# The first attention's output projection as whole fp32 products

## The chip, the cores and the metric

One core of a Trainium2 chip runs the whole kernel. The metric is the device time of one execution in microseconds (us). The engines of the core are called as in the profile: PE (TensorE), DVE (VectorE), ACT (ScalarE), POOL (GpSimd), and SP, whose only work here is to issue transfers.

## The reference, cut to what matters

The kernel computes two transformer blocks for 256 tokens and 1024 features. The change lies in the first mixer of the first block, an attention with 8 heads, and what follows it:

```python
o = causal_softmax_attention(q, k, v, (DN + DR) ** -0.5)      # 8 heads, 256 tokens, 128 features each
y = merge_heads(o) @ w_o                                       # 256x1024 @ 1024x1024, fp32
...
x = layer_norm(DEEPNORM_ALPHA * x + mod[:, 2] * y, ln_g[i, 0], ln_b[i, 0])
hin = x * (1.0 + mod[:, 4]) + mod[:, 3]
y = conv_ffn(hin, ...)
```

`mod` is a product of a conditioning vector with a 1024x6144 matrix; its parts are needed as gate, scale and shift.

## The kernel before, in words

**Two ways to multiply.** Most products are split. A unit of weights (128 rows by 1024 numbers) lands in `raw` as fp32; ACT writes a rounded copy `w_hi` (`ahead`, L1199), DVE writes the rest `w_lo` = `raw` - `w_hi` (`ahead`, L1730), and PE makes three products in the fast format fp32r: `token_product` (L592 to L594) adds high x high, high x low and low x high. The left side (here `o_hi`, `o_lo`) is split in the same way. The other way is the whole product: PE takes fp32 numbers as they are, straight from `raw`. The input projections of the first attention are made so (L911, L967, L996, L1000); the profile counts two matmul records for each of them.

**Rings.** `raw` holds three chunks of two units (2 x 512 KB). The weights come in a fixed list of chunks: for this place the four chunks of `mla_o` (units kt = 0, 1; 2, 3; 4, 5; 6, 7), then the first feed-forward network's `ffa` 0, `ffb` 0, `ffa` 1, `ffb` 1, `ffo` 0. A chunk's transfer waits in `free_chunk` on SP until the chunk three places before it has left `raw`. `split0` is the first unit that is split: chunks before it are left when PE has used them (`w_used`), chunks from it on when DVE has made their low parts (`w_lo_ready`). `w_hi` and `w_lo` hold six units.

**The attention loop.** It runs over t = -1 to 9, one head a step, on all engines at once. PE: scores of head t+1 (L749, L752), transposes of head t-1's probabilities (L768), the output of head t-2 into one bank (L782, L784), then `mla_beside(t)`: the rest of the input projection (t = 0, 1), the fold of modulation group 1 (t = 3), and at t = 4 to 8 the row units kt = 0 to 4 of the output projection (`row_unit`, 4 blocks of 128 tokens x 512 columns). ACT: exponential, scaling of the probabilities, copies out of the banks, and `ahead` for one unit a step, by the table `beside_units["mla"]`. DVE: the row maxima (L1980, L1982), reciprocals (L2001), its `ahead` for one unit, `o_lo` (L2005), and `modulate`, which adds one 128-row slice of `mod`'s matrix at a time (L1759, L1762) from two slots of `modraw` that POOL's queue fills (L517). The output bank is single: PE may write head h only when head h-1 has been taken out of it, here when `o_lo` is there (`o_ready`).

**The end of the projection.** `out_projection` folds modulation group 2 (L684), then takes the last three units (kt = 5, 6, 7) block by block. Each block that is done raises `acc_done`; the three `w_used` of these units come with the last block. DVE adds the blocks to `x` (`block_sum`, L1823, L1827); ACT makes the squares of the layer norm (L1222), the roots (L1238) and half of the normed rows (L1244). PE fills gaps with `keep_busy` products (L691), turns the rows (L737), ACT evicts them (L1261), and the feed-forward network starts (L609).

**ACT's program between attention and norm** is, in this order: the transfers of the norm's gain and offset rows, a table load, `ahead(last_unit[0] + TAIL)`, that is the high parts up to the third unit behind `mla_o` (the first unit of `ffb` 0), and `layer_norm(0)`.

Of the kernel before, what the change touches and what calls it, by code (L numbers as in the profile page):

```python
# [16 lines left out]
P = 128  # L17
# [190 lines left out]
def build(nc, w, consts, out):  # L208
# [34 lines left out]
    with ExitStack() as ctx:  # L243
# [148 lines left out]
        def raw_unit(u):  # L392
# [16 lines left out]
        split0 = unit0("mla_o", 0)  # L409

        beside_units = {
            "mla": {t: split0 + t + 1 - AHEAD for t in range(-1, 9)},
# [161 lines left out]
        def _(pe):  # L574
# [113 lines left out]
            def keep_busy(count):  # L688

                for _ in range(count):  # L690
                    pe.matmul(bank[0][:, 0:S], o_hi[:, 0:P], tiles(o_hi, 0, 1), start=True, stop=True,  # L691
                              skip_group_check=True)

            def norm_turns(n):
# [4 lines left out]
                keep_busy(5)  # L699
                pe.wait_ge(sem("acc_read"), 4 * p + 3)  # L700
                keep_busy(5)
                pe.wait_ge(sem("acc_read"), 4 * p + 4)
                keep_busy(5)
# [19 lines left out]
                for t in range(2):  # L723
                    if t:
                        pe.wait_ge(stage("offset_ready", n), 2 * order(n) + 2)
                        keep_busy(5)
                        pe.wait_ge(stage("rooted", n), 2 * order(n) + 2)
                        keep_busy(5)
# [27 lines left out]
            def attention(kind, scores, value, pair, beside):  # L756

                h0 = HEAD[kind]
                for t in range(HEADS + 2):
# [12 lines left out]
                    if t >= 2:  # L772
                        h = t - 2
                        g = h0 + h
                        pe.wait_ge(sem("probT_ready"), g + 1)
                        if pair and h >= 2 and h % 2 == 0:
                            pe.wait_ge(sem("pair_read"), outs0[kind] + h // 2)
                        if not pair and h:
                            pe.wait_ge(sem("o_ready"), g)
                        dst = bank[3][:, 0:S]  # L780
                        pt = head_cols(probT, g % 2)
                        pe.matmul(dst, value(h, 0), pt[:, 0:S], start=not (pair and h % 2), stop=False,  # L782
                                  skip_group_check=True)
# [8 lines left out]
            heads = {"mla_o": [kt + 1 for kt in range(KT)], "moba_o": [8 + kt + 1 for kt in range(KT)],  # L792
                     "attn_o": [16 + kt // 2 + 1 for kt in range(KT)],
                     "lru_o": [20 + kt // 2 + 1 for kt in range(KT)]}
# [7 lines left out]

            def row_unit(name, kt):

                u = unit0(name, 0) + kt
                start_unit(u)
                pe.wait_ge(sem("o_ready"), heads[name][kt])
                for t, h in BLOCKS:
                    ins = row_block(u, (o_hi, o_lo), kt, t, h, kt == 0, False)
                ins.then_inc(sem("w_used"), 1)  # L810

            def out_projection(name, g=None, parts=range(4)):

                u0 = unit0(name, 0)
# [4 lines left out]
                for kt in range(KT - TAIL, KT):  # L819
                    start_unit(u0 + kt)  # L820
                    pe.wait_ge(sem("o_ready"), heads[name][kt])
                for t, h in BLOCKS:
                    for kt in range(KT - TAIL, KT):
                        ins = row_block(u0 + kt, (o_hi, o_lo), kt, t, h, False, kt == KT - 1)
# [364 lines left out]
        def _(act):  # L1189
# [126 lines left out]
            def attention(kind, pair, first, beside=lambda t: None):  # L1316
# [3 lines left out]
                for t in range(-1, HEADS + 2):  # L1320
# [392 lines left out]
        def _(dve):  # L1713
# [250 lines left out]
            def attention(kind, pair, bias_of, beside=lambda t: None, after=lambda t: None):  # L1964
                h0 = HEAD[kind]
                units = beside_units[kind]
                for t in range(-1, HEADS + 2):
# [34 lines left out]
                    if t >= 2 and not pair:  # L2002
                        o = t - 2
                        dve.wait_ge(sem("o_hi_ready"), h0 + o + 1)
# [276 lines left out]
            o_low(of, 0, 16)  # L2281

            def fgt_after(t):
# [9 lines left out]
                if t == 8:  # L2293
                    o_low(of, 1, 16)
# [4 lines left out]
            o_low(of, 2, 16)  # L2299
            o_low(of, 3, 16)  # L2300
# [99 lines left out]
            o_low(kk, 0, 20)  # L2400
            o_low(kk, 1, 20)
# [5 lines left out]
            for m in (2, 3):  # L2407
                o_low(kk, m, 20)
# [52 lines left out]
```

## Time and profile before

| | |
|---|---|
| median of 3 runs | 917.16 us (915.67 to 917.41) |
| the profiled execution | 916.04 us, of which the span of the trace is 914.2 |
| PE busy | 854.4 us (93%) |
| DVE busy | 717.6 us (78%) |
| ACT busy | 508.3 us (56%) |
| POOL busy | 86.1 us (9%) |
| mean granted clock of PE | 0.986 of full speed |
| first attention's loop | from about 76.6 to 128.3 us of the span |
| end of its projection | 137.7 us; the feed-forward network starts at 143.9 us |

Busy shares are means over stages with different limits. What the change is worth is read from the stretch between 76 and 144 us.

### The profile page before, as it was taken

What the parts mean: (1) busy time and instruction counts of PE and PEld (TensorE: products, weight loads), DVE (VectorE), ACT (ScalarE), POOL (GpSimd) and SP (SyncE); (2) the same over time, 40 slices, a digit from 0 to 9 for tenths busy, and PEclk for the clock granted to TensorE, in tenths of its full rate; (3) what the DMA queues carried; (4) which work ended last, traced back from release to release, by engine and by line L of the source; (5) the groups of instructions that cost most, each with busy time, mean ns of one, the idle gap of its engine ahead of it and who ended that gap; (6) DMA issues with size and microseconds to landing.
All of it is one profiled execution on the core that took longest, in us unless ns stands there. A gap on an engine that the chain in (4) does not pass through costs nothing.

```text
span 914.2 us, 14870 instructions
## 1 busy us (share of the span) xinstructions
PE 854.4 (93%) x5722; PEld 778.6 (85%) x5722; DVE 717.6 (78%) x1134; ACT 508.3 (56%) x877; POOL 86.1 (9%) x123
## 2 busy tenths in 40 slices
PE   3989889999999999999999999999799999998986
PEld 3767679999999989999898999999679899888875
DVE  4786878887878878789888787676778867788887
ACT  2225747445444466468473445544465767756784
POOL 2110100010000000032000022110000000000120
PEclk9999999999999999999999999999999999999989
DMA  9996674788888658986857889987445674537431
GB/s 317 365 336 225 228 263 146 231 274 283 301 318 294 231 184 283 381 324 200 310 163 266 293 241 272 275 255 243 138 148 171 213 277 161 161 129 241 139 138 47
DMA packets 124998, 216.31 MB, mean 237 GB/s; under 512 B 12507, under 2 KB 98247, under 8 KB 118784
## 3 DMA queue, kind: packets, MB, share of 16 engines
q1 hardware_dynamic: 108156, 133.48, 44.3%
q0 software_dynamic: 13808, 73.51, 23.0%
q10 hardware_dynamic: 2964, 8.37, 3.0%
q8 instruction: 46, 0.75, 0.3%
q14 instruction: 24, 0.20, 0.1%
HBM read 214.18 MB, written 1.15 MB: 236 GB/s over the span
## 4 chain that ended last, share of the span: by engine, by line
PE 40%; DVE 29%; DMA 13%; ACT 11%; issue 7%; POOL 0%; DVEq 0%; ACTq 0%; POOLq 0%
DVE w_lo L1730 7%; DMA modraw<-in_mod_w 6%; PE bank L586 6%; PE bank L587 6%; PE bank L588 6%; DMA raw<-in_ffn_w_in 5%; DVE modsum L1762 5%; PE bank L592 5%; PE bank L593 5%; PE bank L594 5%; ACT w_hi L1199 3%; DVE of L1762 3%; PE bank L691 2%; ACT kk L1261 1%; DMA raw<-in_moba_w_in 1%
## 5 line engine op out<-in xcount | busy, mean ns | idle before, releaser
L1730 DVE TENSOR_TENSOR w_lo<-raw,w_hi 128x1024 fp32r<-128x1024 f32 (+1 forms) x236 | 278.1, 1215 | 68.1 <-ACT w_hi L1199 67.6
L586 PE MATMUL bank<-h_hi,w_hi 128*128 128x256 f32 x1072 | 308.1, 287 | 8.1 <-DVE w_lo L1730 8.1
L587 PE MATMUL bank<-h_lo,w_hi 128*128 128x256 f32 x1072 | 304.7, 284 | 0.0
L588 PE MATMUL bank<-h_hi,w_lo 128*128 128x256 f32 x1072 | 304.6, 284 | 0.0
L1199 ACT ACTIVATE w_hi<-raw 128x1024 fp32r<-128x1024 f32 (+1 forms) x236 | 237.0, 1035 | 64.6 <-DMA raw<-in_moba_w_in 20.5
L586 PEld LDWEIGHTS bank<-h_hi,w_hi 128*128 128x128 f32 x1072 | 207.1, 193 | 10.6 <-issue 8.2
L587 PEld LDWEIGHTS bank<-h_lo,w_hi 128*128 128x128 f32 x1072 | 207.2, 193 | 1.3 <-issue 0.5
L588 PEld LDWEIGHTS bank<-h_hi,w_lo 128*128 128x128 f32 x1072 | 207.0, 193 | 0.0
L592 PE MATMUL bank<-w_hi,o_hi 128*128 128x512 f32 x304 | 122.2, 402 | 1.1 <-DVE o_lo L2039 0.5
L593 PE MATMUL bank<-w_lo,o_hi 128*128 128x512 f32 x304 | 119.1, 392 | 0.0
L594 PE MATMUL bank<-w_hi,o_lo 128*128 128x512 f32 x304 | 119.1, 392 | 0.0
L1762 DVE SCALAR_TENSOR_TENSOR modsum<-modraw,small,modsum 128x2048 f32<-128x2048 f32 (+1 forms) x46 | 88.8, 1930 | 8.0 <-DMA modraw<-in_mod_w 5.9
L592 PEld LDWEIGHTS bank<-w_hi,o_hi 128*128 128x128 f32 x304 | 57.5, 189 | 14.3 <-issue 2.6
L594 PEld LDWEIGHTS bank<-w_hi,o_lo 128*128 128x128 f32 x304 | 57.5, 189 | 12.5
L593 PEld LDWEIGHTS bank<-w_lo,o_hi 128*128 128x128 f32 x304 | 57.7, 190 | 11.2 <-issue 0.5
L1383 ACT ACTIVATE kk<-kk 128x512 f32<-128x512 f32 x22 | 13.9, 632 | 85.3 <-DVE kk L2032 85.3
L517 POOL DMA_DIRECT2D modraw<-in_mod_w x48 | 25.7, 535 | 355.7 <-DVE modsum L1762 137.7
L517 POOL DMA_DIRECT2D modraw<-in_ada_w x32 | 17.5, 548 | 377.7 <-DVE modsum L1762 198.5
L1762 DVE SCALAR_TENSOR_TENSOR of<-modraw,small,of 128x2048 f32<-128x2048 f32 (+1 forms) x21 | 41.9, 1995 | 3.2 <-issue 0.8
L1389 ACT ACTIVATE o_hi<-kk 128x512 fp32r<-128x512 f32 x22 | 13.9, 632 | 44.9 <-DVE kk L2036 44.9
L1378 ACT ACTIVATE kk<-bank,cols 128x256 f32<-128x256 f32 x44 | 22.4, 558 | 24.6 <-PE bank L588 24.6
L2039 DVE TENSOR_TENSOR o_lo<-kk,o_hi 128x512 fp32r<-128x512 f32 x22 | 15.2, 693 | 16.7 <-ACT o_hi L1389 16.7
(320 smaller groups left out, 1268.5 us busy)
## 6 DMA issues: line engine op xcount, KB each, us to landing
raw<-in_ffn_w_in SPq DMA_DIRECT2D x88, 512.0 KB, 6.5
modraw<-in_mod_w POOLq DMA_DIRECT2D x32, 1024.0 KB, 6.9
raw<-in_ffn_w_out SPq DMA_DIRECT2D x44, 512.0 KB, 7.7
modraw<-in_ada_w POOLq DMA_DIRECT2D x16, 1024.0 KB, 5.4
raw<-in_attn_w_in SPq DMA_DIRECT2D x26, 512.0 KB, 5.5
raw<-in_moba_w_in SPq DMA_DIRECT2D x24, 512.0 KB, 9.0
modraw<-in_mod_w POOLq DMA_DIRECT2D x20, 512.0 KB, 5.3
modraw<-in_ada_w POOLq DMA_DIRECT2D x16, 512.0 KB, 4.7
```

The costliest lines, as they stand in the source:

```text
L517: pool.dma_start(modraw[:, slot, at:at + src.shape[1]], src).then_inc(sem(f"mod_in{slot}"), 16)
L586: pe.matmul(dst, cut(hi(u)), a_hi, start=first, stop=False, skip_group_check=True)
L587: pe.matmul(dst, cut(hi(u)), a_lo, start=False, stop=False, skip_group_check=True)
L588: return pe.matmul(dst, cut(lo(u)), a_hi, start=False, stop=last, skip_group_check=True)
L592: pe.matmul(dst, a_hi, cut(hi(u)), start=first, stop=False, skip_group_check=True)
L593: pe.matmul(dst, a_hi, cut(lo(u)), start=False, stop=False, skip_group_check=True)
L594: return pe.matmul(dst, a_lo, cut(hi(u)), start=False, stop=last, skip_group_check=True)
L691: pe.matmul(bank[0][:, 0:S], o_hi[:, 0:P], tiles(o_hi, 0, 1), start=True, stop=True, skip_group_check=True)
L1199: act.activation(hi(v), raw_unit(v), ACT.Copy).then_inc(sem("w_hi_ready"), 1)
L1378: act.activation(tiles(conv, s, s + 1), bank[0][:, t * S:(t + 1) * S], ACT.Identity, bias=cb[:, f:f + 1], scale=w2[:, 2 * FT + f:2 * FT + ...
L1730: dve.tensor_tensor(lo(v), raw_unit(v), hi(v).bitcast(F32), ALU.subtract).then_inc(sem("w_lo_ready"), 1)
L1762: ins = dve.scalar_tensor_tensor(acc, src, ck, acc, ALU.mult, ALU.add)
```

## The change

The four chunks of `mla_o` are no longer split: `split0` moves behind them, and `beside_units["mla"]` is empty. PE multiplies in whole fp32, from `raw` and from an fp32 copy of each head's output that ACT writes into `qz` (the queries' tile, whose head h is no longer needed). DVE's `o_lo` is gone for this attention, and the wait for the output bank is on ACT's copy (`o_full`). `keep_busy` of the first norm multiplies the identity (128x128 fp32), since `o_hi` holds nothing yet. The counts of later waits are lowered to match.

```diff
-        split0 = unit0("mla_o", 0)
+        split0 = unit0("mla_o", 3) + 2

         beside_units = {
-            "mla": {t: split0 + t + 1 - AHEAD for t in range(-1, 9)},
+            "mla": {},
...
-            def keep_busy(count):
+            def keep_busy(count, heads=True):
                 for _ in range(count):
+                    if not heads:
+                        pe.matmul(bank[0][:, 0:P], ident, ident, start=True, stop=True, skip_group_check=True)
+                        continue
...
-                        if not pair and h:
-                            pe.wait_ge(sem("o_ready"), g)
+                        if kind == "mla" and h:
+                            pe.wait_ge(sem("o_full"), h)
+                        if kind == "moba" and h:
+                            pe.wait_ge(sem("o_ready"), h)
...
+            def start_row(name, kt):
+
+                u = unit0(name, 0) + kt
+                if name == "mla_o":
+                    start_whole(u)
+                    pe.wait_ge(sem("o_full"), kt + 1)
+                else:
+                    start_unit(u)
+                    pe.wait_ge(sem("o_ready"), heads[name][kt])
+
+            def head_block(name, kt, t, h):
+
+                u = unit0(name, 0) + kt
+                if name == "mla_o":
+                    return pe.matmul(bank[4 + 2 * t + h][:, :], tiles(qz, kt, kt + 1)[:, t * P:(t + 1) * P],
+                                     raw_unit(u)[:, 512 * h:512 * h + 512], start=kt == 0, stop=kt == KT - 1,
+                                     skip_group_check=True)
+                return row_block(u, (o_hi, o_lo), kt, t, h, kt == 0, kt == KT - 1)
...
                         if not pair:
                             act.wait_ge(sem("head_out"), h0 + h + 1)
-                            act.activation(tiles(o_hi, h, h + 1), bank[3][:, 0:S], ACT.Copy).then_inc(
-                                sem("o_hi_ready"), 1)
+                            if kind == "mla":
+                                act.activation(tiles(qz, h, h + 1), bank[3][:, 0:S], ACT.Copy).then_inc(
+                                    sem("o_full"), 1)
+                            else:
+                                act.activation(tiles(o_hi, h, h + 1), bank[3][:, 0:S], ACT.Copy).then_inc(
+                                    sem("o_hi_ready"), 1)
...
-                    if t >= 2 and not pair:
+                    if t >= 2 and kind == "moba":
```

Without a change in the text of `free_chunk`, the move of `split0` changes what four transfers wait for. On SP, before, from the last chunk of `mla_o` to `ffb` 1 (two rows are one chunk, the first row carries the wait):

```order
L456 DMA raw<-in_mla_w_o 128x1024 [waits w_lo_ready]
L456 DMA raw<-in_mla_w_o 128x1024
L456 DMA raw<-in_ffn_w_in 128x4x256 [waits w_lo_ready]
L456 DMA raw<-in_ffn_w_in 128x4x256
L456 DMA raw<-in_ffn_w_in 128x4x256 [waits w_lo_ready]
L456 DMA raw<-in_ffn_w_in 128x4x256
L456 DMA raw<-in_ffn_w_in 128x4x256 [waits w_lo_ready]
```

The same place in the changed program:

```order
L456 DMA raw<-in_mla_w_o 128x1024 [waits w_used]
L456 DMA raw<-in_mla_w_o 128x1024
L456 DMA raw<-in_ffn_w_in 128x4x256 [waits w_used]
L456 DMA raw<-in_ffn_w_in 128x4x256
L456 DMA raw<-in_ffn_w_in 128x4x256 [waits w_used]
L456 DMA raw<-in_ffn_w_in 128x4x256
L456 DMA raw<-in_ffn_w_in 128x4x256 [waits w_used]
L456 DMA raw<-in_ffn_w_in 128x4x256
L456 DMA raw<-in_ffn_w_in 128x4x256 [waits w_lo_ready]
```

The order of the transfers is the same. The last chunk of `mla_o`, `ffa` 0, `ffb` 0 and `ffa` 1 now wait for PE's use of `mla_o` units 1, 3, 5 and 7 in place of DVE's low parts of these units; `ffb` 1 waits for the low parts of `ffa` 0, as before.

On ACT, from the last steps of the attention into the layer norm, before (`w_in1_1`, `w_in2_0`, ... are the landings of the halves of `raw`'s three slots):

```order
L1199 ACTIVATE w_hi<-raw 128x1024 [waits w_used,w_in1_1]
L1329 ACTIVATE probT<-bank2 128x384 [waits head_out,prob_turned]
L1348 ACTIVATE o_hi<-bank3 128x256 [waits head_out]
L1199 ACTIVATE w_hi<-raw 128x1024 [waits w_used,w_in2_0]
L1329 ACTIVATE probT<-bank2 128x384 [waits head_out,prob_turned]
L1348 ACTIVATE o_hi<-bank3 128x256 [waits head_out]
L1199 ACTIVATE w_hi<-raw 128x1024 [waits w_used,w_in2_1]
L1348 ACTIVATE o_hi<-bank3 128x256 [waits head_out]
L1212 DMA bias<-in_ln_g 128x1024
L1214 DMA vv<-in_ln_b 128x1024
L1199 ACTIVATE w_hi<-raw 128x1024 [waits w_used,w_in0_0]
L1222 ACTIVATE qz,nstat<-x,nstat 128x512 [waits pivot]
```

and now:

```order
L1368 ACTIVATE qz<-bank3 128x256 [waits head_out]
L1348 ACTIVATE probT<-bank2 128x384 [waits head_out,prob_turned]
L1368 ACTIVATE qz<-bank3 128x256 [waits head_out] x2
L1231 DMA bias<-in_ln_g 128x1024
L1233 DMA vv<-in_ln_b 128x1024
L1237 ACT_TABLE_LOAD
L1237 ACTIVATE nstat<-ones 128x1
L1218 ACTIVATE w_hi<-raw 128x1024 [waits w_in2_0]
L1218 ACTIVATE w_hi<-raw 128x1024 [waits w_in2_1]
L1218 ACTIVATE w_hi<-raw 128x1024 [waits w_in0_0]
L1241 ACTIVATE qz,nstat<-x,nstat 128x512 [waits pivot]
```

Eight splits have left the loop. The three that remain, both units of `ffa` 0 and the first of `ffb` 0, now stand in one row directly ahead of the norm's first squares.

On PE, at the end of the projection in the changed program (L684 folds group 2, L821 is a whole product, L692 `keep_busy`, L740 turns the rows):

```order
L684 MATMUL bank<-cst,kk 128x128 [waits fold_summed,mod_summed]
L684 MATMUL bank<-cst,kk 128x128 x3
L684 MATMUL bank<-cst,kk 128x128 [waits fold_summed]
L684 MATMUL bank<-cst,kk 128x128 x3
L821 MATMUL bank<-raw,qz 128x512 [waits o_full,w_in1_1,w_in1_0,w_in0_1]
L821 MATMUL bank<-raw,qz 128x512 x11
L692 MATMUL bank<-cst 128x128 [waits fold_summed]
L692 MATMUL bank<-cst 128x128 x4
L692 MATMUL bank<-cst 128x128 [waits acc_read]
```

Twelve whole products stand where 36 fp32r products stood; nothing is moved past them.

## Rows read from the trace of the kernel before

**Rows 1.** Busy time, clock and DMA of stretches (start:end of the span, us)

```profile
core 0: us, PE busy (x) PEld busy (x) DVE busy (x) ACT busy (x) POOL busy (x), PEclk, DMA share, GB/s
76.00:103.00 27.00, 22.48 (x114) 17.41 (x113) 18.55 (x45) 19.95 (x49) 1.06 (x2) 1.00 0.59 206
...
120.00:129.00 9.00, 6.86 (x31) 5.64 (x30) 6.47 (x8) 2.21 (x4) 1.97 (x4) 0.81 0.78 252
...
138.00:144.00 6.00, 5.37 (x42) 4.63 (x41) 4.25 (x15) 4.39 (x10) 0.00 (x0) 1.00 0.20 71
144.00:345.00 201.00, 199.52 (x1409) 186.74 (x1410) 164.10 (x214) 104.90 (x144) 12.17 (x20) 1.00 0.73 254
```

**Rows 2.** Timeline of PE: start, us, operation [idle before <-releaser]

```profile
80.98 1.88 PE L1000 MATMUL bank<-raw,vv 128*128 128x512 f32 x4
82.69 0.38 PE L749 MATMUL bank<-kk,qz 128*128 128x128 f32 x2
...
103.26 0.47 PE L592 MATMUL bank<-w_hi,o_hi 128*128 128x512 f32 x1
...
106.11 0.38 PE L749 MATMUL bank<-kk,qz 128*128 128x128 f32 x2
```

**Rows 3.** Timeline of PE, its waits in the attention and the projection

```profile
93.17 0.46 PE L749 MATMUL bank<-kk,qz 128*128 128x128 f32 x2 [2.07 <-ACT kk L1462]
...
96.12 0.67 PE L782 MATMUL bank<-probT,vv 128*128 128x256 f32 x2 [1.08 <-DVE o_lo L2005]
...
98.38 1.95 PE L679 MATMUL bank<-modsum,ones 128*128 128x512 f32 x4 [1.37 <-DVE modsum L1762]
...
122.56 0.67 PE L782 MATMUL bank<-probT,vv 128*128 128x256 f32 x2 [2.14 <-DVE o_lo L2005]
...
123.20 0.74 PE L592 MATMUL bank<-w_hi,o_hi 128*128 128x512 f32 x1
...
127.62 0.59 PE L782 MATMUL bank<-probT,vv 128*128 128x256 f32 x2
...
129.46 0.47 PE L592 MATMUL bank<-w_hi,o_hi 128*128 128x512 f32 x1 [0.15 <-DVE o_lo L2005]
```

**Rows 4.** Timeline of DVE: modulation slices, the last of groups 1 and 2

```profile
95.89 2.34 DVE L1762 SCALAR_TENSOR_TENSOR modsum<-modraw,small,modsum 128x2048 f32<-128x2048 f32 x1
...
126.78 1.27 DVE L1762 SCALAR_TENSOR_TENSOR kk<-modraw,small,kk 128x1024 f32<-128x1024 f32 x1
```

**Rows 5.** DMA issues, 98 to 127 us: source, KB each, median us to landing

```profile
modraw<-in_mod_w POOLq DMA_DIRECT2D x8, 512.0 KB, 4.7
```

**Rows 6.** Timeline of ACT: splits and copies in the attention, then the norm

```profile
91.02 1.04 ACT L1199 ACTIVATE w_hi<-raw 128x1024 fp32r<-128x1024 f32 x1
91.97 1.06 ACT L1462 ACTIVATE kk<-bank 128x512 f32<-128x512 f32 x2
...
130.75 1.04 ACT L1199 ACTIVATE w_hi<-raw 128x1024 fp32r<-128x1024 f32 x1
134.53 0.72 ACT L1222 ACTIVATE qz<-x,nstat 128x512 f32<-128x512 f32 x1 [2.73 <-DVE nstat L1835]
...
135.86 0.72 ACT L1222 ACTIVATE qz<-x,nstat 128x512 f32<-128x512 f32 x1 [0.51 <-DVE x L1827]
...
141.17 0.29 ACT L1238 ACTIVATE nstat<-nstat 128x1 f32<-128x1 f32 x1
```

**Rows 7.** Timeline of PE: after the projection's last product

```profile
137.74 1.35 PE L691 MATMUL bank<-o_hi 128*128 128x256 f32 x10
...
143.87 0.36 PE L609 MATMUL bank<-h_hi,w_hi 128*128 128x256 f32 x1 [0.46 <-DVE h_hi L1870]
```

**Rows 8.** Landing of the 512 KB halves of `ffa`/`ffb`: two at 152.8 us, 36 from 150 to 400

```profile
DMA to landing us min/median/max: 4.6/5.1/5.6
DMA to landing us min/median/max: 3.9/5.9/9.1
```

**Rows 9.** Timeline of PE: a group before and behind another idle time

```profile
62.07 3.52 PE L996 MATMUL bank<-vv,raw 128*128 128x256 f32 x8 [2.33 <-DVE of L2142]
...
68.01 1.89 PE L996 MATMUL bank<-vv,raw 128*128 128x256 f32 x8
```

More of the change, by code:

```diff
@@ L698, in norm_turns @@
                 pe.wait_ge(sem("fold_summed"), fold_n[0])
-                keep_busy(5)
+                keep_busy(5, n > 0)
                 pe.wait_ge(sem("acc_read"), 4 * p + 3)
-                keep_busy(5)
+                keep_busy(5, n > 0)
                 pe.wait_ge(sem("acc_read"), 4 * p + 4)
-                keep_busy(5)
+                keep_busy(5, n > 0)
                 if n == 4:
@@ L725, in norm_turns @@
                         pe.wait_ge(stage("offset_ready", n), 2 * order(n) + 2)
-                        keep_busy(5)
+                        keep_busy(5, n > 0)
                         pe.wait_ge(stage("rooted", n), 2 * order(n) + 2)
-                        keep_busy(5)
+                        keep_busy(5, n > 0)
                     for m in range(KT):
@@ L789, in _ @@
             outs0 = {"mla": 0, "moba": 8, "swa": 0, "fgt": 4}
-            heads = {"mla_o": [kt + 1 for kt in range(KT)], "moba_o": [8 + kt + 1 for kt in range(KT)],
-                     "attn_o": [16 + kt // 2 + 1 for kt in range(KT)],
-                     "lru_o": [20 + kt // 2 + 1 for kt in range(KT)]}
+            heads = {"moba_o": [kt + 1 for kt in range(KT)], "attn_o": [8 + kt // 2 + 1 for kt in range(KT)],
+                     "lru_o": [12 + kt // 2 + 1 for kt in range(KT)]}
             def row_block(u, a, k, t, h, first, last):
@@ L801, in _ @@
             BLOCKS = [(0, 0), (0, 1), (1, 0), (1, 1)]
+            def start_row(name, kt):
[13 more added lines that the diff above has]
+                return row_block(u, (o_hi, o_lo), kt, t, h, kt == 0, kt == KT - 1)
             def row_unit(name, kt):
-                u = unit0(name, 0) + kt
-                start_unit(u)
-                pe.wait_ge(sem("o_ready"), heads[name][kt])
+                start_row(name, kt)
                 for t, h in BLOCKS:
-                    ins = row_block(u, (o_hi, o_lo), kt, t, h, kt == 0, False)
+                    ins = head_block(name, kt, t, h)
                 ins.then_inc(sem("w_used"), 1)
             def out_projection(name, g=None, parts=range(4)):
-                u0 = unit0(name, 0)
                 for kt in range(row_units[name], KT - TAIL):
@@ L819, in out_projection @@
                 for kt in range(KT - TAIL, KT):
-                    start_unit(u0 + kt)
-                    pe.wait_ge(sem("o_ready"), heads[name][kt])
+                    start_row(name, kt)
                 for t, h in BLOCKS:
                     for kt in range(KT - TAIL, KT):
-                        ins = row_block(u0 + kt, (o_hi, o_lo), kt, t, h, False, kt == KT - 1)
+                        ins = head_block(name, kt, t, h)
                         if (t, h) == BLOCKS[-1] and kt < KT - 1:
@@ L2001, in attention @@
                         dve.reciprocal(st[:, 6:8], st[:, 4:6]).then_inc(sem("inverse_ready"), 1)
-                    if t >= 2 and not pair:
+                    if t >= 2 and kind == "moba":
                         o = t - 2
-                        dve.wait_ge(sem("o_hi_ready"), h0 + o + 1)
+                        dve.wait_ge(sem("o_hi_ready"), o + 1)
                         dve.tensor_tensor(tiles(o_lo, o, o + 1), bank[3][:, 0:S], tiles(o_hi, o, o + 1).bitcast(F32),
@@ L2280, in _ @@
             mixed(0)
-            o_low(of, 0, 16)
+            o_low(of, 0, 8)
             def fgt_after(t):
@@ L2293, in fgt_after @@
                 if t == 8:
-                    o_low(of, 1, 16)
+                    o_low(of, 1, 8)
                     mixed(2)
@@ L2298, in _ @@
             mixed(3)
-            o_low(of, 2, 16)
-            o_low(of, 3, 16)
+            o_low(of, 2, 8)
+            o_low(of, 3, 8)
             dve.wait_ge(sem("lam_exp"), 1)
@@ L2399, in _ @@
             gated_rows(1)
-            o_low(kk, 0, 20)
-            o_low(kk, 1, 20)
+            o_low(kk, 0, 12)
+            o_low(kk, 1, 12)
             ahead(unit0("l_gate", 2) + 1 + AHEAD)
@@ L2407, in _ @@
             for m in (2, 3):
-                o_low(kk, m, 20)
+                o_low(kk, m, 12)
             out_projection("lru_o", lambda i: fold(10, (0, 1)) if i == 2 else None)
```

## The prediction

> **What bounds the kernel now.** I read the busy time by stretches first. From 144 us on PE works 199.52 of 201 us [rows 1], so in the first feed-forward network a later start is a later end: nothing there has slack to give it back. Ahead of it PE has idle time: 4.5 us between 76 and 103, 2.1 us between 120 and 129, and a clock of 0.81 in the second of these stretches [rows 1]. Next I read PE's timeline for who ends these waits [rows 3]: ACT's copies of keys at 93.17 (2.07 us), `o_lo` at 96.12 (1.08), the modulation at 98.38 (1.37), `o_lo` again at 122.56 (2.14). From 103.26 to 119.9 PE doesn't wait at all. So the attention is bound by PE with a few waits that DVE's and ACT's load makes. The stretch from PE's last product at 137.74 to the network's first at 143.87 [rows 7] is bound by the chain of the norm, which starts on ACT at 134.53, while PE is still multiplying [rows 6].
>
> **PE's own work.** The trace has the new product: four records at 80.98 are two whole products of 128x512, and the next operation follows at 82.69 [rows 2], so one takes 1.71 / 2 = 0.855 us. A row unit of four takes 3.42 us in place of 106.11 - 103.26 = 2.85 [rows 2]: +0.57 for each of the five beside the loop, +2.85. The tail of 12 blocks takes 12 x 0.855 = 10.26 in place of 137.74 - 129.46 = 8.28 [rows 3, 7]: +1.98.
>
> **What the attention gains.** ACT's split at 91.02 stands directly ahead of the copies of keys at 91.97 [rows 6], and DVE's splits and the late reciprocal stand ahead of that. Without them ACT's copies are done by about 90.2, before PE asks at 91.1: the wait of 2.07 goes. `o_lo` no longer holds the output bank: 1.08 goes. The last slice of modulation group 1 at 95.89 [rows 4] waits for DVE alone, not for its data; I follow DVE's order without 3 splits, which puts its end at about 95.1 in place of 98.23, so PE's fold starts near 95.25 in place of 98.38. The three waits are thus worth 3.1 us in all, not their sum of 4.5, since DVE's own order then ends last. From t = 4 to 7 PE is alone on the path. At t = 8 the wait of 2.14 goes, because ACT's copy of the head before is long made. What follows it goes too: the row unit from 123.20 to 127.62 took 4.42 us against 2.85, all in the stretch with the low clock [rows 1, 2, 3], which is 1.57 us; with PE unbroken I expect full clock. The last `o_lo` wait and the gap at the fold are 0.2. Sum to the end of the projection: -3.1 + 2.85 - 2.14 - 1.57 - 0.2 + 1.98 = **-2.2 us**, an end at 135.6.
>
> Bounds: the fold of group 2 needs the slice that before was done at 126.78 + 1.27 = 128.05 [rows 4]. Its loads land in 4.7 us [rows 5], two slots, so about eight slices follow each other at 2.4 to 3.6 us; counted from the first at 100 us the last is done at 121 to 128, and I take 124, just when PE gets there. If it is as late as before, the fold stands where it stood, the tail is 1.98 longer, and the end is 139.6 (+1.9). If all three early waits were worth their full 4.5 the end is 134.1 (-3.6).
>
> **What the norm loses.** This is the larger term. `ffb` 0 is loaded into the slot of `mla_o` units 4 and 5. Before, that slot was free when DVE had split unit 5; now PE must have used unit 5, and in the tail this is told only in the last block, two whole products ahead of its end: 135.6 - 1.7 = 133.9. (`ffa` 0 waits only for unit 3, used at about 119.4, and is there in time.) ACT, however, has the split of `ffb` 0's first half directly ahead of the norm's squares, and executes in order. A half of such a chunk lands 3.9 to 9.1 us after its issue, median 5.9; two that were issued with little else on the queues took 4.6 and 5.6 [rows 8]. The DMA share falls to 0.20 after 138 us [rows 1], so I take the first half's 4.6: landed at 138.5 to 138.6. Then 1.04 for the split [rows 6], and the squares start at about 139.7: 4.1 us **after** the projection's end, where before they started 137.74 - 134.53 = 3.21 us ahead of it [rows 6, 7].
>
> Queued behind the split on ACT are all squares, both roots and the normed rows; DVE waits for the squares before the third and fourth block sum, PE waits for these and for the normed rows. From the first squares to the network's first product it took 143.87 - 134.53 = 9.34 us [rows 6, 7]; 0.5 of it was a wait for a block sum that will now be long made [rows 6], and 0.1 more of that kind, so 8.7. The network starts 4.1 + 8.7 = 12.8 us after the projection in place of 143.87 - 137.74 = 6.13: **+6.7 us**. With landings of 3.9 or 6.9 it is +6.0 or +9.0.
>
> The page "DMA: Bandwidth & Descriptors" of the Trainium skill, section on the anatomy of one DMA, fits a transfer on POOL's path as 2.0 us and its bytes at 436 GB/s. For 512 KB that is an estimate of 3.2 us, shorter than any half in rows 8. By it this term would be +5.3 and the forecast 1.4 us lower; I go by the rows.
>
> **The clock.** PE then has nothing but 10 to 25 tiny products between 135.6 and about 148. After waits of 2.14 and 2.33 us the trace shows half speed: the unit at 123.20 lost 1.57 us, and the eight records at 62.07 took 3.52 us in place of 1.89, a loss of 1.63 [rows 3, 9]. This gap is longer. The loss may fall on the turns, which are little, or on the network's first products, which are all on the path: 0 to 2.5 us, of which I take **+1.2**. By the Trainium skill, page "TensorE: Matmul & The Clock Gate", part 4, turns in transpose mode don't count as activity in the way products do; by that the network would start at half speed and this term would be the 1.6 of the rows above. No row here separates the two.
>
> **What costs nothing.** Eight splits fewer on ACT (8.3 us) and eight on DVE, and eight `o_lo`: their gain in time is already in the waits above; the rest lies beside PE. `ffa` 1 is now issued at the projection's end and lands by about 142, `ffb` 1 by 145; ACT asks for them 4 us into the network, about 152, so they are hidden; without that cover each us late would show in full. The `keep_busy` products of the first norm change only their operands. Later stages change only in the counts of waits.
>
> **Sum.** -2.2 + 6.7 + 1.2 = +5.7 us. Against the profiled execution of 916.04 that is 921.7. The median of the runs shown is 1.1 us above that execution and would give 922.9; I say 922.5.
>
> **Rivals.**
> *The load costs more and the modulation comes late.* The rows' later landing (6.9, within 3.9 to 9.1 [rows 8]), group 2's fold as before, the full clock loss: +1.9 + 9.0 + 2.5 = +13.4, or 929 to 930. For it: the gain and offset rows of the norm are on the queues at the same time. Against it: the queues are otherwise empty then. Chance 0.1.
> *The terms cancel.* The attention gains 3.6, the load lands in 3.9, no clock is lost: -3.6 + 6.0 = +2.4, about 918.5 to 919.5; it takes a little more to come within 0.2% of 917.16 (915.3 to 919.0). Against it: all three must go well. Chance 0.07.
> *ACT doesn't wait: faster.* If `ffb` 0's slot were released so that its first half lands and is split before DVE's first pivot, some 3 us ahead of the projection's end, the norm would run as before and only the -2.2 would be left: 914.5. That needs the release about 8.8 us ahead of the end, nearly the whole tail, in place of 1.7. Against it stands the order of the program: the count for unit 5 is raised in the last block. For it only that a chain on three engines can have slack that I don't see. Chance 0.04.
> My forecast (919 to 926) has 0.79.
>
> **How the numbers follow.** About 0.2% (1.8 us) is what a measurement of this kernel can tell from no change. Slower by more: 0.79 + 0.1 = 0.89; within: 0.07; faster: 0.04. The likeliest case's own range is 919 to 926; the range that holds 8 in 10 reaches from 918.8 to 926.5, since the middle case ends just below it and most of the dear one above it.
>
> **What would show it.** Right: no waits of PE at the output bank; a whole product every 0.855 us; the projection ends at 134 to 137; ACT idle before the third `w_hi` of its row, ended by DMA of `in_ffn_w_in`, and the first squares 3 to 6 us behind PE's last product; PE idle for 5 us or more in one piece; the network starts at 147 to 151. Wrong: squares ahead of the projection's end; a fold of group 2 that waits for the modulation; or idle time of PE within the network that takes the delay up.

## The result and the profile after

The changed kernel takes 921.01 us (median of 5, 919.23 to 922.91) against 917.16 of the kernel before (median of 5, 915.32 to 917.41). The ratio is 1.005, 95% interval 1.003 to 1.007: slower by 0.5%. Its profiled execution took 922.91 us, with a span of 921.0.

I read the change between stations of PE's timeline. The first station, the first scores of the attention, moves by up to 1.7 us between executions of any kernel here (75.04 to 76.72 us), so all distances below are counted from it.

PE's timeline of the changed kernel, with the same columns as [rows 2, 3, 7]:

```profile
75.61 0.38 PE L752 MATMUL bank<-kk,qz 128*128 128x128 f32 x2
...
93.73 1.96 PE L679 MATMUL bank<-modsum,ones 128*128 128x512 f32 x4 [1.30 <-DVE modsum L1785]
...
98.69 3.60 PE L821 MATMUL bank<-raw,qz 128*128 128x512 f32 x8
102.13 0.38 PE L752 MATMUL bank<-kk,qz 128*128 128x128 f32 x2
...
123.07 1.04 PE L684 MATMUL bank<-cst,kk 128*128 128x128 f32 x8
123.95 10.47 PE L821 MATMUL bank<-raw,qz 128*128 128x512 f32 x24
134.25 1.28 PE L692 MATMUL bank<-cst 128*128 128x128 f32 x10
139.05 1.38 PE L692 MATMUL bank<-cst 128*128 128x128 f32 x10 [3.52 <-DVE prob L1846]
141.02 2.50 PE L692 MATMUL bank<-cst 128*128 128x128 f32 x10 [0.58 <-DVE prob L1846]
143.31 1.49 PE L740 MATMUL bank<-cst,x 128*128 128x128 f32 x8
144.63 2.40 PE L692 MATMUL bank<-cst 128*128 128x128 f32 x20
146.87 1.04 PE L740 MATMUL bank<-cst,x 128*128 128x128 f32 x8
148.38 0.35 PE L609 MATMUL bank<-h_hi,w_hi 128*128 128x256 f32 x1 [0.48 <-DVE h_hi L1893]
```

A row unit takes 102.13 - 98.69 = 3.44 us, the tail 134.25 - 123.95 = 10.30, so a whole product takes 0.86. Of the waits in [rows 3] only that at the fold of group 1 is left, and from that fold on PE never waits until 134.25. Then it has nothing to do: the network starts 14.1 us later, where before it was 6.1 [rows 7].

ACT's timeline, the columns as in [rows 6]:

```profile
125.55 2.19 ACT L1218 ACTIVATE w_hi<-raw 128x1024 fp32r<-128x1024 f32 x2
136.25 1.06 ACT L1218 ACTIVATE w_hi<-raw 128x1024 fp32r<-128x1024 f32 x1 [8.51 <-DMA raw<-in_ffn_w_in]
137.21 0.70 ACT L1241 ACTIVATE qz<-x,nstat 128x512 f32<-128x512 f32 x1
...
142.91 0.29 ACT L1257 ACTIVATE nstat<-nstat 128x1 f32<-128x1 f32 x1
147.35 2.38 ACT L1280 ACTIVATE kk<-bank,lncol 128x256 f32<-128x256 f32 x5 [4.14 <-PE bank L740]
```

This is the stall: 8.51 us of ACT for one landing, ahead of the last of three splits, and the squares behind it at 137.21, 2.96 us after the projection's end. DVE's timeline shows who is held with it: between the second and the third block sum DVE waits 3.25 us for the squares.

```profile
134.65 0.22 DVE L1865 SCALAR_TENSOR_TENSOR nstat<-nstat 128x1 f32<-128x1 f32 x1
138.12 0.16 DVE L1868 SCALAR_TENSOR_TENSOR nstat<-nstat 128x1 f32<-128x1 f32 x1 [3.25 <-ACT qz L1241]
```

The transfer, issued at 132.7, in the answer for its line:

```profile
L456 SPq DMA_DIRECT2D raw<-in_ffn_w_in x2: 367/438/508, 132.7 to 133.1; - x2
DMA to landing us min/median/max: 3.5/4.1/4.6
```

In the kernel before the same chunk was issued at 122.1.

Stretches of the changed kernel, columns as in [rows 1]:

```profile
76.00:103.00 27.00, 25.70 (x124) 19.16 (x124) 16.50 (x48) 17.70 (x51) 2.09 (x4) 1.00 0.52 177
...
120.00:129.00 9.00, 9.00 (x31) 4.75 (x30) 3.66 (x4) 3.87 (x5) 0.53 (x1) 1.00 0.98 339
129.00:138.00 9.00, 6.53 (x23) 3.37 (x21) 5.31 (x16) 1.75 (x4) 0.00 (x0) 1.00 0.54 181
138.00:144.00 6.00, 4.36 (x24) 4.17 (x25) 4.85 (x18) 4.24 (x11) 0.00 (x0) 0.73 0.92 292
```

PE's idle time has moved from the attention (25.7 of 27 us busy, before 22.5) to the norm, and so has the low clock: 0.73 from 138 to 144, where 120 to 129 had 0.81 before.

### The profile page after: what moved, and what is told of

It reads as the page before. It is cut to its first block, busy times and chain, and to the rows that moved or that the text cites. A ratio compares the mean times of both kernels' runs of the same rounds, so it can differ in the third digit from the quotient of the medians.

```text
span 921.0 us, 14822 instructions
## 1 busy us (share of the span) xinstructions
PE 860.3 (93%) x5715; PEld 774.0 (84%) x5715; DVE 707.8 (77%) x1118; ACT 501.0 (54%) x869; POOL 82.5 (9%) x123
## 4 chain that ended last, share of the span: by engine, by line
PE 47%; DVE 26%; DMA 10%; ACT 10%; issue 6%; POOL 0%; DVEq 0%; ACTq 0%; SPq 0%; POOLq 0%
DVE w_lo L1753 7%; DMA raw<-in_ffn_w_in 6%; PE bank L586 6%; PE bank L588 6%; PE bank L587 6%; PE bank L592 4%; DVE modsum L1785 4%; PE bank L594 4%; PE bank L593 4%; DMA modraw<-in_mod_w 3%; ACT w_hi L1218 3%; PE bank L821 3%; DVE of L1785 2%; PE bank L694 1%; PE bank L755 1%
## 5 line engine op out<-in xcount | busy, mean ns | idle before, releaser
L1753 DVE TENSOR_TENSOR w_lo<-raw,w_hi 128x1024 fp32r<-128x1024 f32 (+1 forms) x228 | 268.2, 1214 | 68.5 <-ACT w_hi L1218 68.1
L1218 ACT ACTIVATE w_hi<-raw 128x1024 fp32r<-128x1024 f32 (+1 forms) x228 | 228.6, 1035 | 73.7 <-DMA raw<-in_moba_w_in 20.2
L592 PE MATMUL bank<-w_hi,o_hi 128*128 128x512 f32 x272 | 108.8, 400 | 3.6 <-DVE o_lo L2299 2.3
L593 PE MATMUL bank<-w_lo,o_hi 128*128 128x512 f32 x272 | 106.1, 390 | 0.0
L594 PE MATMUL bank<-w_hi,o_lo 128*128 128x512 f32 x272 | 106.1, 390 | 0.0
L592 PEld LDWEIGHTS bank<-w_hi,o_hi 128*128 128x128 f32 x272 | 51.2, 188 | 15.4 <-issue 4.7
L594 PEld LDWEIGHTS bank<-w_hi,o_lo 128*128 128x128 f32 x272 | 51.1, 188 | 10.9
L593 PEld LDWEIGHTS bank<-w_lo,o_hi 128*128 128x128 f32 x272 | 51.2, 188 | 10.1 <-issue 0.5
L821 PE MATMUL bank<-raw,qz 128*128 128x512 f32 x64 | 28.5, 593 | 0.0
```

What stands on the lines that cost most here:

```text
L592: pe.matmul(dst, a_hi, cut(hi(u)), start=first, stop=False, skip_group_check=True)
L593: pe.matmul(dst, a_hi, cut(lo(u)), start=False, stop=False, skip_group_check=True)
L594: return pe.matmul(dst, a_lo, cut(hi(u)), start=False, stop=last, skip_group_check=True)
L821: return pe.matmul(bank[4 + 2 * t + h][:, :], tiles(qz, kt, kt + 1)[:, t * P:(t + 1) * P], raw_unit(u)[:, 512 * h:512 * h + 512], start=kt ...
L1218: act.activation(hi(v), raw_unit(v), ACT.Copy).then_inc(sem("w_hi_ready"), 1)
L1753: dve.tensor_tensor(lo(v), raw_unit(v), hi(v).bitcast(F32), ALU.subtract).then_inc(sem("w_lo_ready"), 1)
```

## The experiments

Each time is given as a ratio to the kernel before, run in turn with it on the same chip. The stations of all profiles, in us behind the first scores, worked out from the timelines of PE and ACT ("projection ends" is the start of the first filler record behind it; an fp32r filler's record starts 0.4 us earlier there than a whole one's, so I take 58.2 and 58.6 as the same end):

| kernel | projection ends | first squares | network starts | ratio to before (95%) |
|---|---|---|---|---|
| before, three profiles | 61.1, 60.1, 60.0 | 57.9, 56.8, 56.8 | 67.2, 66.2, 66.1 | 1 |
| changed, two profiles | 58.6, 58.6 | 61.6, 61.8 | 72.8, 73.3 | 1.0058 (1.0037 to 1.008) |
| two splits ahead | 58.6 | 58.2 | 68.8 | 1.0015 (0.9996 to 1.0034) |
| tail of two units | 58.6 | 59.7 | 69.3 | 1.0021 (1.0005 to 1.0037) |
| before, one load held back | 58.5 | 61.9 | 72.2 | 1.0054 (1.0033 to 1.0076) |
| idle splits put back | 63.5 | 66.5 | 77.2 | 1.0113 (1.0094 to 1.0131) |
| gap filled | 58.6 | 61.7 | 72.6 | 1.0055 (1.0035 to 1.0075) |
| two splits ahead, fold first | 58.6 | 54.9 | 66.6 | 1.0011 (0.9998 to 1.0024) |
| changed, fp32r keep_busy | 58.2 | 61.7 | 71.6 | 1.0046 (1.003 to 1.0063) |
| all three | 58.2 | 54.9 | 64.3 | 0.9977 (0.9961 to 0.9992) |
| fold first, ten keep_busy left out | 58.7 | 55.7 | 65.1 | 0.997 (0.9955 to 0.9984) |

**The changed kernel once more.**

> The changed kernel once more, beside the next ones on the same chip. Every theory: 3 to 5 us over before (about 920 to 922); first squares of the norm about 3 us behind the projection's last product, with ACT idle before them until ffb 0's first half lands.

921.96 us. The squares start 3.2 us behind the projection's end, ACT's wait for the landing is 8.12 us. The loss stands.

**Two splits ahead of the norm.** The queries' tile is both the head outputs that PE still reads and the target of the squares; in the changed kernel ACT's wait for `ffb` 0 also kept them apart. Without that wait the squares need one of their own.

```diff
-            ahead(last_unit[0] + TAIL)
+            ahead(last_unit[0] + TAIL - 1)
             layer_norm(0)
...
                 if h == 0:
                     act.wait_ge(sem("pivot"), 2 * n + t + 1)
+                    if n == 0 and t == 1:
+                        act.wait_ge(sem("w_used"), last_unit[0] - 1)
```

> ACT splits only the two units of ffa 0 ahead of the norm; ffb 0's first half is split behind the norm, with the next units. The squares of the third half block get a wait for PE's use of unit 5, since they write the tile it reads. Theory 1 (the loss is ACT waiting for ffb 0 ahead of the squares): the distance from the projection's last product to the network's first falls from 14.1 us to 6 to 7, and the time falls by 6 to 8 us against the changed kernel, to 913 to 915, below before. Theory 2 (the loss is PE's longer whole products, the norm's wait lies beside something else): no more than 1 us better than the changed kernel.

916.81 us, ratio 1.0015: about 4 us of the changed kernel's loss are gone, and the network starts 4.0 us earlier than in the profile behind the result. The stall is shown. But the gain is less than I expected, and the distance from the projection's end is 10.1 us, not 6 to 7. ACT's first squares tell why:

```profile
133.22 0.72 ACT L1241 ACTIVATE qz<-x,nstat 128x512 f32<-128x512 f32 x1 [5.33 <-DVE nstat L1860]
```

Now DVE is late: its first block sum stands behind two low parts and the fold.

**A tail of two units.** ACT's order stays; PE takes unit 5 as a row unit, so that the slot is free earlier.

```diff
-                for kt in range(row_units[name], KT - TAIL):
+                tail = TAIL - (name == "mla_o")
+                for kt in range(row_units[name], KT - tail):
                     row_unit(name, kt)
```

> ACT's order as in the changed kernel; PE takes unit 5 as a row unit ahead of the fold, so that ffb 0's slot is free about 6.8 us ahead of the projection's end in place of 1.7. Theory 1: landed about 3 us ahead of the end, squares start 2 us ahead of it; 5 to 7 us better than the changed kernel, 914 to 916. Theory 2: unchanged against the changed kernel, or worse, since the first block is done later.

Ratio 1.0021. It releases the slot by another way and gains 3.4 to 4.0 us on the network's start: the direction of theory 1, but less than it says. ACT still waits 6.38 us, and the squares start 1.0 us behind the projection's end, not 2 ahead. The transfer was issued at 126.8, 7.6 us ahead of the end, but it then met others: the DMA share was 0.76 to 1.12 between 126 and 134 us, and this half took 7.6 us to land, where the changed kernel's took 3.5. An earlier release in a busier stretch is worth less than the time by which it is earlier.

**One load held back in the kernel before.**

```diff
             def free_chunk(n):
-                if 2 * (n - RAW) < split0:
+                if 2 * (n - RAW) < split0 or n == chunk_of[("ffb", 0, 0)]:
```

> The kernel before, all its splits and fp32r products kept; only ffb 0's transfer waits for PE's use of unit 5 in place of DVE's low part of it. Theory 1: squares start 2 to 3 us behind the projection's end in place of 3.2 ahead; 5 to 8 us slower than before (922 to 925). Theory 2: within 1 us of before.

Ratio 1.0054: this one wait alone, with all splits and fp32r products kept, costs as much as the whole change. ACT's timeline has the same rows as the changed kernel's:

```profile
136.28 1.06 ACT L1199 ACTIVATE w_hi<-raw 128x1024 fp32r<-128x1024 f32 x1 [9.47 <-DMA raw<-in_ffn_w_in]
137.24 0.71 ACT L1222 ACTIVATE qz<-x,nstat 128x512 f32<-128x512 f32 x1
```

Its projection ends 1.5 us earlier than in the other profiles of before (58.5 against 60.0 and 60.1). DVE waits 2.4 us for modulation data from 98 to 128 us, where the kernel before waits 3.9 to 4.5. So the load held back may leave room for the modulation's. That is an inference from one profile, and no run tests it.

**The kernel before, a second and a third profile.**

> The kernel before, a second profile, to see how far the stations of the first stages move between executions of one kernel. Theory 1 (the first profile was typical): first scores at 76 to 77, the fold of group 2 at 127 to 129, last product at 137 to 139, network at 143 to 145. Theory 2 (its waits for modulation data were bad luck, as the kernel with ffb 0 alone held back ends its projection at 133.9): fold of group 2 at 124 to 126.

> The kernel before, a third profile. The loop's length from the first scores to the projection's end was 61.1 and 60.1 us in two profiles, 58.6 in every profile of the changed program. Theory 1 (modulation loads set it in the kernel before): again 60 to 61.5, and again a wait at the fold of group 2 or at the output bank. Theory 2 (it is fixed): 60.1 or 61.1 within 0.1.

The fold of group 2 starts at 126.3 and 126.7, between the stations of the two theories. The loop takes 60.1 and 60.0 us, so the profile from which I predicted was 1 us slower in it than the two others. The second one's waits of PE from 72 to 150 us (total, times, longest) are much like those of [rows 3], but its granted clock stays at 1.00 from 120 to 129 us (as in the third profile), where the first had 0.81:

```profile
PE bank L782 <- DVE o_lo L2005: 3.5, 3, 1.7
PE bank L749 <- ACT kk L1462: 2.1, 1, 2.1
PE bank L679 <- DVE modsum L1762: 1.4, 1, 1.4
...
PE bank L684 <- DVE kk L1762: 0.2, 1, 0.2
```

**Idle splits put back.** Into the changed kernel's loop, once a step on each engine, with semaphores that order them and slots that nothing else uses then:

```diff
+                        act.activation(w_hi_f[:, i % UNITS * UL:(i % UNITS + 1) * UL], cst[:, 0:C_COL], ACT.Copy).then_inc(
+                            sem("dummy_hi"), 1)
...
+                        dve.tensor_tensor(w_lo_f[:, at:at + UL], cst[:, 0:C_COL], w_hi_f[:, at:at + UL].bitcast(F32),
+                                          ALU.subtract).then_inc(sem("dummy_lo"), 1)
```

> The changed kernel with eight idle operations on ACT (1024 numbers, the cost of a high part) and eight on DVE (cost of a low part) put back where the splits stood; nothing reads them. Theory 1 (the early end of the projection comes from ACT and DVE being relieved): projection 2 to 3 us later, the waits at the keys and at the fold of group 1 back; network 2 to 3 us later, 923 to 925. Theory 2 (it comes from the output bank and from the held back load): projection within 1 us of the changed kernel, 921 to 922.

The projection ends 4.9 us later, and the wait of 2.1 us at the keys is back:

```profile
92.56 0.46 PE L752 MATMUL bank<-kk,qz 128*128 128x128 f32 x2 [2.08 <-ACT kk L1494]
...
97.25 3.71 PE L679 MATMUL bank<-modsum,ones 128*128 128x512 f32 x4 [0.57 <-DVE modsum L1795]
```

That is more than I expected. The fold of group 1 starts 21.2 us behind the first scores, near the 21.8 of before, as theory 1 says: ACT and DVE without their splits are what lets PE run unbroken. But the waits alone are not the 4.9 us: together they are 1.6 us longer than the changed kernel's. The rest, about 3.3 us, is a low clock behind the wait at the keys (granted clock 0.78 from 90 to 97 us and 0.69 from 97 to 103); the fold's four products take 3.71 us in place of 1.96. The first two profiles of before have the same wait at the keys with the clock at 1.00. So the 4.9 us overstate what the splits themselves cost in this loop.

**The gap filled.**

```diff
-                keep_busy(5, n > 0)
+                keep_busy(5 if n else 32, n > 0)
                 pe.wait_ge(sem("acc_read"), 4 * p + 3)
```

> The changed kernel with 32 in place of 5 keep_busy products directly behind the projection (about 3.8 us, less than PE's gap there). Theory 1 (the half clock behind the gap costs something on the path): clock 1.0 through 138 to 144, turns at 143.3 not slowed, network 0.3 to 1 us earlier. Theory 2 (slow keep_busy products were beside the path): network within 0.2 us at the same distance from the squares, 14.1 us behind the last product less nothing.

The turns at 143.76 take 1.04 us in place of 1.49, at full clock, and the network starts 0.1 and 0.7 us earlier than in the two profiles of the changed kernel. In time (1.0055 against 1.0058) no difference can be told. That is not the price of the clock, for the filling was longer than the gap of 3.5 us: a whole product of the identity takes 0.22 us, so the 27 more took 6.0 us and not the 3.8 that I had in mind. PE is never free before the turns:

```profile
134.38 9.54 PE L692 MATMUL bank<-cst 128*128 128x128 f32 x84
143.76 1.04 PE L740 MATMUL bank<-cst,x 128*128 128x128 f32 x8
```

The tail of two units has the same stall in a shorter form and full clock without any added filler:

```profile
139.20 1.38 PE L692 MATMUL bank<-cst 128*128 128x128 f32 x10 [0.59 <-DVE prob L1847]
140.42 1.04 PE L740 MATMUL bank<-cst,x 128*128 128x128 f32 x8
141.29 2.40 PE L692 MATMUL bank<-cst 128*128 128x128 f32 x20
143.53 1.04 PE L740 MATMUL bank<-cst,x 128*128 128x128 f32 x8
```

From the first squares on (135.39 there, 137.21 in the changed kernel) ACT and DVE do the same rows at the same distances in both, within 0.02 us, up to DVE's normed rows at 6.24 and 6.23. PE starts the first of these products at 3.81 in both. Then the clock parts them: 1.38 us against 2.50 for the five products, 1.04 against 1.49 for the turns, and the network at 9.66 against 11.17 (11.47 in the second profile, whose clock was 0.50 all the way from 138 to 144 us). With the gap filled the turns start at 6.33, against 5.03 in the tail of two units: what the full clock gave, the filling took. So the low clock costs the changed kernel 1.5 us, 1.8 in its second profile.

**The fold ahead of the low parts**, on top of two splits ahead:

```diff
             def out_projection(name, after=lambda i: None):
                 u0 = unit0(name, 0)
+                if name == "mla_o":
+                    after(3)
                 for i in range(row_units[name] // 2, 4):
                     ahead(min(u0 + 2 * i + 1 + AHEAD, u0 + KT - 1 + TAIL - 1))
-                    after(i)
+                    if name != "mla_o":
+                        after(i)
```

> As the kernel with two splits ahead of the norm, and DVE takes the fold of group 2 and the coefficients ahead of ffa 0's low parts, for which it now waits. There the squares started at 133.22, 0.46 us ahead of the projection's end, behind DVE's first block sum, where before they were 3.2 ahead. Theory 1 (that rest is DVE's queue: low parts, then fold, then block sum): block sum at about 129.2 in place of 131.4, squares at 131, network 2 us earlier, 914 to 915.5. Theory 2 (the rest is the chain of the norm or PE's last block): no change against two ahead.

The squares start 3.3 us earlier (54.9) and the network 2.2 us earlier (66.6); the time moves only to 1.0011, which can't be told from 1.0015. The squares are now 3.7 us ahead of the projection's end, where before they were 3.2, and still the network starts 8.0 us behind it. PE's rows show what is left:

```profile
135.36 3.51 PE L692 MATMUL bank<-cst 128*128 128x128 f32 x30
138.71 1.04 PE L740 MATMUL bank<-cst,x 128*128 128x128 f32 x8
139.58 2.40 PE L692 MATMUL bank<-cst 128*128 128x128 f32 x20
141.81 1.04 PE L740 MATMUL bank<-cst,x 128*128 128x128 f32 x8
```

DVE makes the rows for the second turns from 138.82 to 139.82, but PE is at `keep_busy` from 139.58 to 141.81. Ten whole products of the identity have 20 records and take 2.23 us. The ten fp32r products of before took 1.40 (140.90 to 142.30 in its first profile), and there DVE made the rows from 141.70 to 142.70, so the first half came just when they ended. Now the filler is on the path.

**The filler as before.** Three of the kernels tell its cost.

```diff
-                        pe.matmul(bank[0][:, 0:P], ident, ident, start=True, stop=True, skip_group_check=True)
+                        at = split0 % UNITS * UL
+                        pe.matmul(bank[0][:, 0:S], w_hi_f[:, at:at + P], w_hi_f[:, at:at + S], start=True, stop=True,
+                                  skip_group_check=True)
```

> The changed kernel; the keep_busy products of the first norm are fp32r products of 128x256 again (0.14 us each, on the high part of ffa 0, for which PE waits), in place of the whole products of the identity (two records, 0.24 us each). Theory 1 (the ten of them between the turns lie on the path; ACT waits 3 to 4 us for the turns in every run with whole ones): the distance from the first squares to the network falls from 11.2 to 9 to 10, and the time falls by 1 to 2 us against the changed kernel, to 919 to 920.5. Theory 2 (they fill idle time only): no change.

> Two splits ahead of the norm, the fold ahead of the low parts, and fp32r keep_busy together. Theory 1 (these three are all that the change loses in the norm): network at 64 to 65.5 us behind the first scores, where before it was at 66.1 and 67.2; 913 to 915, 1 to 3 us below before. Theory 2 (something else in the norm is lost, since the kernel with the first two was still at 66.6): about before, 915 to 917.

> As the kernel with the fold first; whole keep_busy products stay, but the ten between the two groups of turns are left out. Theory 1 (they are on the path, about 2.2 us): network about 2 us earlier than with them, 8.0 to 6.0 us behind the projection's end, 913.5 to 915. If the clock needs them: half clock in the turns or in the network's first products, and 1 to 2 us of it lost again.

In the changed kernel the fp32r filler brings the network 1.2 to 1.7 us forward and the ratio to 1.0046, whose interval overlaps that of 1.0058: the stations show the gain, the times do not. On top of the two other edits it is worth 2.3 us of station (66.6 to 64.3) and 3.4 thousandths of time. Leaving out the ten gives about the same (65.1, 0.997). The clock stays at 1.00 in the three stretches from 120 to 144 us of the kernel with all three:

```profile
120.00:129.00 9.00, 9.00 (x30) 4.71 (x29) 5.44 (x10) 3.76 (x5) 0.53 (x1) 1.00 1.00 372
129.00:138.00 9.00, 9.00 (x43) 5.76 (x42) 7.79 (x26) 5.15 (x12) 0.00 (x0) 1.00 0.48 159
138.00:144.00 6.00, 5.54 (x45) 5.17 (x45) 4.82 (x15) 4.77 (x12) 0.00 (x0) 1.00 0.99 318
```

These two kernels beat both of the case: 912.51 and 912.62 us against 915.83 of before in the same call.

## Why the prediction was right, and where not

**The sign and its cause were right.** The step "ACT, however, has the split of `ffb` 0's first half directly ahead of the norm's squares, and executes in order" is confirmed three times: the wait of 8.51 us in the changed kernel, the same loss from holding back that one load alone, and 4 us back when the split is taken away from there. The network started at 148.4, within the 147 to 151 that I gave, and the distance of 14.1 us is a little over the 12.8 + 1.2.

**The attention** was to end 2.2 us earlier. It ends 2.5 us earlier against the profile that I read, and 1.4 us against the two others. The lengths were as read: 0.86 us a product for 0.855. The waits of `o_lo` and of the keys went, the low clock at 123.2 too. One term was that profile's own: the 1.57 us for the unit at the low clock, which the two other profiles don't have. That the relief of ACT and DVE is a cause is shown by the idle splits, which bring the wait at the keys back and the fold of group 1 to its old place; of their 4.9 us about 3.3 are low clock. Three things here were not as I had them. The forecast of 1.37 us saved at group 1's fold was right in the place of the fold (18.1 us behind the first scores in place of 21.8) but a wait of 1.30 us stayed in front of it. The modulation's loads still held DVE (5.9 us), without reaching PE, but only just: the last slice was done at 122.45, 0.6 us ahead of the fold. And the load that was held back may itself have made room for them, which I had not counted; this is not shown.

**The norm's terms were mis-sized, and their sum came out by luck.** Four terms make the 14.1 us from the projection's end to the network. The landing took 3.5 us, not 4.6, so the squares started 2.96 us behind the end and not 4.1. The estimate of 3.2 us that I took from the page "DMA: Bandwidth & Descriptors" of the Trainium skill, which is for POOL's path, was nearer than my row. That row came from a busier stretch (DMA share 0.43 from 150 to 153 us, against 0.06 from 132 to 134 in the changed kernel); the 7.6 us in the tail of two units go the other way.

For the chain from the squares I had 8.7 us. DVE's normed rows came 6.23 us behind the squares, where before it was 7.17:

```profile
143.44 1.00 DVE L1905 TENSOR_SCALAR x<-x,nstat 128x512 f32<-128x512 f32 x2
...
141.70 1.00 DVE L1882 TENSOR_SCALAR x<-x,nstat 128x512 f32<-128x512 f32 x2
```

(the second row is of the kernel before). Before, the network started 2.17 us behind these rows, so the chain alone is an estimated 6.23 + 2.17 = 8.4 us: the block sums' waits that I took off were 0.9 us and not 0.6. The low clock cost 1.5 us against my 1.2. It fell on the filler and the turns, and not on the network's first products.

The fourth term I had put at nothing, and this step was wrong: "The `keep_busy` products of the first norm change only their operands". A whole product has two records, the ten of them between the turns last 2.2 us at full clock, and they are on the path. In the tail of two units, at full clock, the network starts 9.66 us behind the squares, 1.3 us more than the chain's 8.4. Putting the fp32r ones back is worth 1.2 us with the stall and 2.3 without it. So 2.96 + 8.4 + 1.3 + 1.5 = 14.1, where I had 4.1 + 8.7 + 0 + 1.2 = 14.0: the filler that I missed stood in for a landing that I had too long.

Of the signs that I named, one was at its edge and one did not come. The squares started 2.96 us behind PE's last product in the first profile (3.2 in the second), where I had 3 to 6. PE was never idle for 5 us in one piece: its longest wait was 3.5 us (3.7 in the second), behind five filler products. That `ffa` 1 and `ffb` 1 would stay hidden was right: ACT splits from 152.13 on with no wait.

**A loss behind the loss.** I had let DVE's queue pass, since ACT would be later. It would have been the next limit: with the stall gone, squares at 58.2 behind the low parts and the fold, 54.9 with the fold first. The units of `ffa` 0 were split at 117.8 and 123.8 in the loop before, and are split from 125.5 on now: their splits stand behind the loop, and their halves, released by PE's use of unit 3 and issued at 118.2, land 4.6 to 8.0 us later.

**When the clock came back.** Two stretches of the changed kernel, ahead of the network at 148.4 (PEclk stands behind POOL's column):

```profile
141.00:144.00 3.00, 2.98 (x14) 2.98 (x15) 2.14 (x9) 2.18 (x5) 0.00 (x0) 0.50 0.75 235
144.00:147.00 3.00, 3.00 (x28) 3.00 (x27) 0.44 (x1) 0.00 (x0) 0.00 (x0) 0.96 0.00 0
```

The clock is back at its upper level before the network starts. By my reading of the page "TensorE: Matmul & The Clock Gate" of the Trainium skill, part 4, by which turns don't count as activity, the network would have started at half speed. The trace doesn't show that. In the second stretch PE makes turns and ten whole products, so the rule itself is not refuted.

**What follows behind the network's start.** The stations say +5.5 to +7.2 us against profiles of before. The times say +3.9 in the first comparison (2.8 to 6.4 by its interval) and 0.58% or 5.3 us in the second (3.4 to 7.3). From the network's start to the end of the span the three profiles of before take 770.3, 771.7 and 770.3 us, the two of the changed kernel 772.6 and 769.6. So within this scatter nothing behind gives the delay back, as I had said of the network, and nothing adds to it. One wait is worth a note: near the end, at the last output projection, PE waits 2.3 us for an `o_lo` in the changed kernel's first profile, the one with 772.6. Such a wait of 0.6 to 2.4 us is in eight of the eleven profiles of altered kernels and in none of the three of before, but not in the changed kernel's second one. Whether the change makes it likelier stays open.

## What to carry to other kernels

When work is taken off an engine, look at what its semaphore released: here the low parts of the weights were also what freed the landing slots. One load went out at 132.7 in place of 122.1 us, and that release alone cost 5 us, at a place where ACT executes in order and the norm's chain stood behind the wait. Before a load is waited for, ask what stands behind the wait; a prefetch step in front of a latency chain is only free as long as its data is early. And count filler work as work: a product that keeps the clock up is on the path whenever the data is there first, and its cost changes with its form. To price a low clock, compare with a run that keeps it high without more filler.

## What the runs showed of the hardware

- A whole fp32 product of 128 x 512 takes 0.86 us and has two records; three fp32r ones that stand for it take 0.69. On 128 x 128 the whole product takes 0.22 us against 0.14 for an fp32r one of 128 x 256.
- After 3.5 us without work PE ran at the lower of its two levels, 1.2 GHz (granted clock 0.50 from 141 to 144 us); in the tail of two units, where the longest idle time there was 1.6 us, it stayed at 2.4 GHz. From the first squares to the network this was 11.17 against 9.66 us. 27 more filler products kept the clock up too, but took 6.0 us themselves and gave back at most 0.7.
- A 512 KB half landed 3.5 us after its issue with few other transfers under way (DMA share 0.06 in the 2 us around the issue), and 7.6 us after it in the tail of two units with a DMA share of 0.76 to 1.12; the kernel before showed 3.9 to 9.1 [rows 8].
